# Expert rows gathered by two transfers from two tables instead of one from a joint table, with separate rings of six and ten

## The chip, the cores and the metric

The kernel runs on one core of one Trainium2 chip. The metric is device time in microseconds of one execution, the median of several runs. Engines: PE (TensorE), DVE (VectorE), ACT (ScalarE), POOL (GpSimd), SP (SyncE); "PEq" or "SPq" is an engine's sequencer. All tensors are float32.

## What is computed

One layer of a bidirectional backbone over 640 tokens (128 of a prompt, 512 of a sample, five blocks of 128) with width 1024: projections, forward and backward SSD and mLSTM scans, a gated merge with an output projection, and then a PEER expert stage, the part that is changed:

```
def peer_ffn(h, w_q, keys1, keys2, u_tab, v_tab):     # blocks of 128 tokens
    def block(xb):
        q = (xb @ w_q).reshape(128, 8, 2, 128)
        ...                                            # scores, two top-16, top-16 of the sums
        e = i1[ci // 16] * 128 + i2[ci % 16]           # (128 tokens, 8 heads, 16 experts)
        gate = softmax(sc)
        act = gelu(einsum('thkd,td->thk', u_tab[e], xb))
        return einsum('thk,thkd->td', gate * act, v_tab[e])
```

u_tab and v_tab have 16,384 rows of 1024 float32 (4 KB). Every token takes 16 experts in each of 8 heads, and needs of each its row of u_tab (for a dot product with the token) and its row of v_tab (to be added with a weight).

## The kernel before

`programme` (line 1765) runs three parts one after the other: modulation and normalisation, projection and the backward scans, then `experts` (line 1145), which holds the rest: for each of the five blocks the forward scan, the merge of the branches and the output projection, and the expert stage of the block before, woven together. Every engine has a program of its own there (`@block.sync`, `gpsimd`, `scalar`, `tensor`, `vector`), and the order in each comes from `interleave` (line 1221): it goes over heads m = -2 .. 39 and over eight groups n of a head; at each point it calls a step of the scan of the next block, a step of its merge, and `body(m, n)`, the expert work. The four engines other than POOL run this same list, in order, each waiting on semaphores for the others; on DVE the body comes before the scan and merge steps of the point, elsewhere behind them. Heads 0 to 29 or so have a scan and merge of a later block beside them, the last ten have none.

A **slot** is one expert of one head for 128 tokens: u = m * 16 + s, 640 slots in all. Its way through the engines:

- DVE `choose` and `number_of` (lines 1659, 1702) find the 16 expert numbers of head m two heads to one head ahead, and write `idx[:, h % 4, :]` and `gate` (lines 1718 to 1723, semaphore `chosen`). Before it overwrites an entry of four heads ago it waits for `diag_ready`.
- POOL (lines 1326 to 1333) has nothing else to do in this part: it issues one indirect DMA for each slot, which gathers for each of 128 partitions the row `idx` of `peer_uv`, u row and v row side by side, 8 KB a partition and 1 MB a slot, into `expert[:, u % 8, :]`. It waits for `slot_free`, so that the product of slot u - 8 is done.
- DVE `dot_pair` (line 1647) waits for slots 2n and 2n+1 to land, and for each multiplies the u half with the tokens and adds up (`tensor_tensor_reduce`, 128 x 1024, line 1654), then raises `dots_ready`.
- ACT `run` (line 1410): gelu, times gate, then a diagonal matrix `diag[:, u % 8, :]` for each of the two slots, then `diag_ready`.
- PE `products` (line 1531): for each slot two matmuls of 512 columns, diag times the v half, added up in `acc` over all 128 slots of a block; then `slot_free` goes up by one (line 1538).

PE also computes each head's queries from `w_head` (1 MB a head, loaded through ACT's queue in rows of 1 KB) and scores. SP loads what the scans and the merge need: `scratch_qkT` and `scratch_xbcT` (1 MB in rows of 512 B; line 723 issues the one that the prediction speaks of, and PE waits for it at line 821), projections, and twelve pieces of `w_out` a block (1 MB each).

The memory for gathered rows is `expert`, 8 slots x 8 KB = 64 KB a partition.

Of the kernel before, what the change touches and what calls it, by code (L numbers as in the profile page):

```python
# [5 lines left out]
P = 128  # L6
D = 1024
# [10 lines left out]
HP, TOPK = 8, 16  # L18
# [24 lines left out]
def bc_last(ap, n):  # L43

    shape = list(ap.shape) + [n]
    return ap.unsqueeze(len(ap.shape)).to_broadcast(shape)


def semaphores(nc, ctx, prefix=""):

    taken = []

    def sem(name):
        taken.append(nc.alloc_semaphore(prefix + name))
        return taken[-1]

    def give_back():
        nc.clear_and_free_semaphores(taken)
        nc.all_engine_barrier()

    ctx.callback(give_back)
    return sem
# [1073 lines left out]
ORDER = (0, 1, 2, 3, 4)  # L1136
HEADS = BLOCKS * HP
RING, GROUPS = 8, 8
SCAN_STEPS = 29
MERGE_FROM, MERGE_TO = 21, 62  # L1140
PIECE_AT = (34, 35, 37, 39, 41, 42, 44, 46, 48, 49, 51, 53)
# [3 lines left out]
def experts(nc, dr, t):  # L1145

    with ExitStack() as ctx:
        sb = lambda n, s, d=F32: ctx.enter_context(nc.sbuf_tensor("e_" + n, s, d))
        sem = semaphores(nc, ctx, "e_")

        expert = sb("expert", [P, RING, 2 * D])
        w_head, keys = sb("w_head", [P, KT, 2 * P]), sb("keys", [P, 2, P])
        xb = [sb(f"xb{i}", [P, D]) for i in range(2)]
        h2T, qT = sb("h2T", [P, KT, P]), sb("qT", [P, 2, P])
        x1, row_f, f, sq = sb("x1", [P, D]), sb("row_f", [P, D]), sb("f", [P, D]), sb("sq", [P, D], BF16)
# [7 lines left out]
        idx, gate = sb("idx", [P, 4, TOPK], U32), sb("gate", [P, 4, TOPK])  # L1163
# [30 lines left out]
        h2_turned, h2T_half, q_mm, q_moved, s_mm, S_moved, scored = (  # L1194
            sem("h2_turned"), sem("h2T_half"), sem("q_mm"), sem("q_moved"), sem("s_mm"), sem("S_moved"), sem("scored"))
        arg_ready, exp_ready, chosen = sem("arg_ready"), sem("exp_ready"), sem("chosen")
        in_slot, slot_free = [sem(f"in_slot{j}") for j in range(RING)], sem("slot_free")
        dots_ready, diag_ready = sem("dots_ready"), sem("diag_ready")
        f_mm, acc_free, ss_ready, ms_ready, root_ready, y_ready, y_out, x1_in, row_in = (
            sem("f_mm"), sem("acc_free"), sem("ss_ready"), sem("ms_ready"), sem("root_ready"), sem("y_ready"), sem("y_out"),  # L1200
# [20 lines left out]
        def interleave(scan, merge, prepare, body, finish, body_first=False):  # L1221
# [5 lines left out]
            for m in range(-2, HEADS):  # L1227
                for n in range(GROUPS):
# [4 lines left out]
                    if p < BLOCKS:  # L1233
                        if x < SCAN_STEPS:
                            scan(p - 1, x)
# [87 lines left out]

        @block.gpsimd
        def _(pool):
            for u in range(HEADS * TOPK):
                h, s = u // TOPK, u % TOPK
                if s == 0:
                    pool.wait_ge(chosen, h + 1)
                if u >= RING:  # L1330
                    pool.wait_ge(slot_free, u - RING + 1)
                nc.gpsimd.indirect_dma_start(expert[:, u % RING, :], None, dr["peer_uv"],  # L1332
                                             bass.IndirectOffsetOnAxis(idx[:, h % 4, s:s + 1], 0)).then_inc(in_slot[u % RING], 16)

        @block.scalar
        def _(act):
# [122 lines left out]
        def _(pe):  # L1459
# [71 lines left out]
            def products(m, n):  # L1531
                u = m * TOPK + 2 * n
                pe.wait_ge(diag_ready, m * GROUPS + n + 1)
                for j in range(2):
                    for c in range(2):
                        mm = nc.tensor.matmul(acc[:, c * 512:(c + 1) * 512], diag[:, (u + j) % RING, :],  # L1536
                                              expert[:, (u + j) % RING, D + c * 512:D + (c + 1) * 512], start=False, stop=False)
                    mm.then_inc(slot_free, 1)

            def body(m, n):  # L1540
# [34 lines left out]
        def _(dve):  # L1575
# [71 lines left out]
            def dot_pair(m, n):  # L1647
                p = m // HP
                if n == 0 and m >= 2:
                    dve.wait_ge(diag_ready, (m - 1) * GROUPS)  # L1650
                for j in range(2):
                    u = m * TOPK + 2 * n + j
                    dve.wait_ge(in_slot[u % RING], (u // RING) * 16 + 16)
                    nc.vector.tensor_tensor_reduce(expert[:, u % RING, 0:D], expert[:, u % RING, 0:D], xb[p % 2][:, :], 1.0, 0.0,  # L1654
                                                   ALU.mult, ALU.add, dots[:, m % 2, 2 * n + j:2 * n + j + 1])
                dve.drain()  # L1656
                dve.sem_inc(dots_ready, 1)
# [44 lines left out]
            def number_of(c, n):  # L1702
                if n == 0:
                    nc.vector.tensor_tensor(hot[:, :, :, :].rearrange("p c k j -> p (c k) j"), bc_last(flat(pickf[:, :, :]), TOPK),
                                            t["iota"][:, :].unsqueeze(1).to_broadcast([P, 2 * TOPK, TOPK]), ALU.is_equal)
                    dve.drain()
                    nc.vector.tensor_tensor(hot[:, :, :, :], hot[:, :, :, :], i16f[:, :, :].unsqueeze(2).to_broadcast([P, 2, TOPK, TOPK]),
                                            ALU.mult)
                    dve.drain()
                elif n == 1:  # L1710
                    nc.vector.tensor_reduce(number[:, :, :], hot[:, :, :, :], AX, ALU.add)
                    dve.wait_ge(exp_ready, c + 1)
                    nc.vector.tensor_reduce(total[:, 0:1], expo[:, :], AX, ALU.add)
                    dve.drain()
                    nc.vector.scalar_tensor_tensor(number[:, 0, :], number[:, 0, :], float(P), number[:, 1, :], ALU.mult, ALU.add)
                    nc.vector.reciprocal(total[:, 1:2], total[:, 0:1])
                    dve.drain()
                    if c >= 4:
                        dve.wait_ge(diag_ready, (c - 3) * GROUPS)
                    nc.vector.tensor_copy(idx[:, c % 4, :], number[:, 0, :])  # L1720
                    nc.vector.tensor_scalar(gate[:, c % 4, :], expo[:, :], total[:, 1:2], None, ALU.mult)
                    dve.drain()
                    dve.sem_inc(chosen, 1)
# [57 lines left out]
def cat(*a, axis=-1):  # L1781
    import numpy as np
    return np.concatenate(a, axis=axis)


def tiles(w, n=512):

    import numpy as np
    rows, columns = w.shape
    return np.ascontiguousarray(w.reshape(rows // P, P, columns // n, n).transpose(2, 1, 0, 3))  # L1790


def cols(v):

    import numpy as np
    v = v.reshape(*v.shape[:-1], v.shape[-1] // P, P)
    return np.ascontiguousarray(np.moveaxis(v, -1, 0))


def layout(i):  # L1800

    import numpy as np
    w = i["w_in"][0]
    z, xbc, dt, q, k, v, o, g, m = np.split(w, np.cumsum([1024, 2048, 32, 1024, 1024, 1024, 1024, 16]), axis=1)
    g = g.reshape(1024, 2, 2, 4).transpose(0, 2, 1, 3).reshape(1024, 16)
    out = {}
    out["x"] = cat(i["x_prompt"].reshape(1, 128, 1024), i["x_sample"].reshape(4, 128, 1024), axis=0)
    out["cvT"] = np.ascontiguousarray(np.moveaxis(cols(cat(i["c_ctx"][None], i["c"], axis=0)), 1, 2))
    out["w_mod"] = tiles(i["w_mod"][0])
    out["b_mod"] = i["b_mod"]  # L1810
    out["gain_rows"] = cat(*[i[n] for n in ("g_mix_pre", "g_mix_post", "g_ffn_pre", "g_ffn_post")])
    out["gains"] = cols(np.stack([i[n][0] for n in ("g_mix_pre", "g_mix_post", "g_ffn_pre", "g_ffn_post", "ssd_norm_g", "mlstm_norm_g")]))
    out["small_rows"] = cat(*[i[n].reshape(1, -1) for n in ("ssd_a_log", "ssd_dt_bias", "ssd_d", "mlstm_i_bias", "mlstm_f_bias", "state_mlstm_m")])
    out["w_big"] = tiles(cat(z, v, o, m, xbc, q, k))
    out["w_small"] = tiles(cat(dt, g), 48)[0]
    out["convT"] = cols(cat(i["conv_w"][0], i["conv_b"], axis=0))
    out["w_out3"] = np.stack([tiles(i[n][0], 1024)[0] for n in ("w_ssd_out", "w_mlstm_out", "w_out")])
    out["w_q"] = tiles(cat(i["peer_w_q"][0][:, 256:], i["peer_w_q"][0][:, :256]), 2048)[0]
    out["keysT"] = np.ascontiguousarray(np.stack([i["peer_keys1"][0].T, i["peer_keys2"][0].T], axis=1))
    out["peer_uv"] = cat(i["peer_u"][0], i["peer_v"][0])  # L1820
    out["state_ssd"] = np.ascontiguousarray(i["state_ssd"].reshape(2, 1024, 128).transpose(0, 2, 1))
    c = cat(i["state_mlstm_c"].reshape(2, 4, 2, 128, 256), i["state_mlstm_n"].reshape(2, 4, 2, 128, 1))
    out["state_c"] = np.ascontiguousarray(c.transpose(0, 3, 1, 2, 4)).reshape(2, 128, 8 * 257)
    return out
# [32 lines left out]
```

## Time and profile before

| | us |
|---|---|
| median of 3 runs | 3037.12 (3036.61 to 3040.8) |
| the profiled execution | 3036.9 |
| its span, first to last instruction | 3035.2 |
| first gather issued | 989.2 |
| last gather issued | 3003.5 |

The profile is one execution on the chip. "Busy" is time in instructions of an engine; digits are tenths of a slice of 1/40 of the span (75.9 us); DMA is the mean busy share of the core's 16 DMA engines. In the tables of stretches the columns are the stretch, its length, then each engine's busy time with the number of instructions, PE's granted clock as a share of full speed, the DMA share (it can exceed 1, as packets overlap) and GB/s. In a group by line, behind the first bar stand busy time and the mean of one instruction in ns, behind the second the engine's idle time just before such instructions and what ended most of it. In a timeline, the brackets hold the idle time before an instruction and what released it.

### The profile page before, as it was taken

The numbers are of one execution on the slowest core, as the hardware profiler recorded it, in microseconds if no ns is written. First come the engines' busy times: TensorE is split into PE (matmuls) and PEld (weight loads), VectorE is DVE, ScalarE is ACT, GpSimd is POOL, SyncE is SP. The second block draws the span as 40 slices with busy tenths as digits, with TensorE's granted clock in tenths as the row PEclk, the third lists the DMA queues.
The fourth block names the chain that finished last, engine by engine and source line by source line (L and its number), as shares of the span: only waits on it lengthen the run. The fifth ranks groups of instructions, "written<-read, shape, count | busy, mean of one in ns | idle before, by whom it ended". The sixth has DMA issues, their size and how long they took to land.

```text
span 3035.2 us, 26191 instructions
## 1 busy us (share of the span) xinstructions
PE 2576.9 (85%) x8280; PEld 1338.9 (44%) x8280; DVE 1527.3 (50%) x3674; ACT 906.9 (30%) x2428; POOL 756.3 (25%) x673
## 2 busy tenths in 40 slices
PE   7999999989956698968988888889697889888886
PEld 3555554444324453434544355444354434333332
DVE  1330022110013775658765666765676756766674
ACT  2100120000012242344432353432363424333332
POOL 0000000000000233333333323423342333443442
PEclk8999999999978899989999999989899999999999
DMA  5122334453354799999899998999998999999997
GB/s 205 72 109 90 104 120 168 157 186 117 116 204 161 295 421 406 410 365 406 326 421 403 423 364 323 413 420 411 376 390 323 421 412 412 424 424 423 424 417 296
DMA packets 226613, 937.70 MB, mean 309 GB/s; under 512 B 15990, under 2 KB 94070, under 8 KB 138664
## 3 DMA queue, kind: packets, MB, share of 16 engines
q0 software_dynamic: 97696, 694.72, 55.1%
q1 hardware_dynamic: 88218, 200.40, 18.3%
q10 hardware_dynamic: 40560, 40.90, 4.0%
q8 instruction: 65, 1.06, 0.1%
q14 instruction: 74, 0.61, 0.0%
HBM read 898.16 MB, written 37.81 MB: 308 GB/s over the span
## 4 chain that ended last, share of the span: by engine, by line
DMA 29%; PE 28%; DVE 5%; issue 4%; ACT 3%; POOL 1%; DVEq 1%; ACTq 0%; SPq 0%; POOLq 0%
PE e_acc L1536 16%; DMA e_expert<-in_peer_uv,e_idx 14%; DMA e_wb<-in_w_out 11%; PE e_B L1469 4%; DMA e_m<-scratch_qkT 4%; PE e_qs L1551 3%; DVE e_expert L1654 2%; PE e_A L1469 1%; ACT e_diag L1421 1%; POOL e_expert L1332 1%; DVEq L1656 1%; PE e_A L841 0%; ACT e_coef L1416 0%; PE e_B L827 0%; DMA e_m<-scratch_proj 0%
## 5 line engine op out<-in xcount | busy, mean ns | idle before, releaser
L1536 PE MATMUL e_acc<-e_expert,e_diag 128*128 128x512 f32 x2560 | 1184.9, 611 | 155.0 <-ACT e_diag L1421 154.1
L1332 POOL DMA_INDIRECT e_expert<-in_peer_uv,e_idx x640 | 737.8, 1153 | 1423.9 <-PE e_acc L1536 1234.4
L1654 DVE CUSTOM_DVE_ANT_0 e_expert<-e_expert,e_xb 128x1024 f32<-128x1024 f32 x640 | 777.7, 1224 | 490.8 <-DMA e_expert<-in_peer_uv,e_idx 472.2
L1536 PEld LDWEIGHTS e_acc<-e_expert,e_diag 128*128 128x128 f32 x2560 | 481.7, 194 | 771.2 <-issue 527.8
L512 PE MATMUL pj<-w_chunk,hT 128*128 128x512 f32 x800 | 353.9, 600 | 9.5 <-DMA w_chunk<-in_w_big 7.3
L1413 ACT ACTIVATE e_act<-e_dots 128x2 f32<-128x2 f32 x320 | 64.9, 203 | 732.6 <-DVEq L1656 727.0
L512 PEld LDWEIGHTS pj<-w_chunk,hT 128*128 128x128 f32 x800 | 152.9, 193 | 193.9 <-issue 190.9
L1421 ACT ACTIVATE e_diag<-ident,e_coef 128x128 f32<-128x128 f32 x640 | 221.9, 394 | 22.3 <-issue 0.4
L482 PE MATMUL pj<-hT,w_chunk 128*128 128x512 f32 x512 | 226.7, 596 | 0.0
L1469 PE MATMUL e_B<-e_wb,e_m 128*128 128x512 f32 x320 | 158.0, 642 | 34.3 <-DMA e_wb<-in_w_out 34.2
L1416 ACT ACTIVATE e_coef<-e_act,e_gate 128x1 f32<-128x1 f32 x640 | 154.1, 287 | 26.7 <-issue 6.3
L1551 PEld LDWEIGHTS e_qs<-e_h2T,e_w_head 128*128 128x128 f32 x1280 | 148.4, 192 | 9.8 <-issue 9.6
L1551 PE MATMUL e_qs<-e_h2T,e_w_head 128*128 128x128 f32 x1280 | 149.7, 275 | 0.0
L482 PEld LDWEIGHTS pj<-hT,w_chunk 128*128 128x128 f32 x512 | 95.5, 192 | 108.1 <-issue 108.1
L463 POOL DMA_DIRECT2D scratch_proj<-tile_out x10 | 8.6, 864 | 479.1 <-ACTq L554 479.1
L553 ACT COPY tile_out<-pj 128x512 f32<-128x512 f32 x50 | 29.4, 588 | 298.2 <-PE pj L512 298.2
L1469 PE MATMUL e_A<-e_wb,e_m 128*128 128x512 f32 x160 | 83.3, 671 | 41.4 <-DMA e_wb<-in_w_out 41.4
L1469 PEld LDWEIGHTS e_B<-e_wb,e_m 128*128 128x128 f32 x320 | 63.4, 205 | 122.6 <-issue 100.3
L1413 ACT ACT_TABLE_LOAD x72 | 92.4, 1283 | 1.8 <-issue 0.6
L607 DVE TENSOR_TENSOR mod_par<-pj,mod_par 2x512 f32<-2x512 f32 x8 | 5.4, 678 | 162.2 <-DMA mod_par<-in_gain_rows 124.2
L308 DVE COPY gt_sums<-pj 128x160 f32<-128x160 f32 x1 | 0.3, 324 | 143.2 <-PE pj L303 143.2
L1469 PEld LDWEIGHTS e_A<-e_wb,e_m 128*128 128x128 f32 x160 | 33.5, 215 | 86.0 <-DMA e_wb<-in_w_out 45.9
(369 smaller groups left out, 2123.4 us busy)
## 6 DMA issues: line engine op xcount, KB each, us to landing
e_wb<-in_w_out SPq DMA_DIRECT2D x60, 1024.0 KB
e_w_head<-in_w_q ACTq DMA_DIRECT2D x39, 1024.0 KB
w_chunk<-in_w_big SPq DMA_DIRECT2D x18, 2048.0 KB, 9.9
w_chunk<-in_w_mod SPq DMA_DIRECT2D x8, 2048.0 KB, 9.0
scratch_proj<-tile_out POOLq DMA_DIRECT2D x10, 1280.0 KB
e_expert<-in_peer_uv,e_idx POOLq DMA_INDIRECT x640
wm<-in_w_mod SPq DMA_DIRECT2D x4, 2048.0 KB, 20.4
e_m<-scratch_mod_rows SPq DMA_DIRECT2D x15, 512.0 KB
```

The costliest lines, as they stand in the source:

```text
L482: nc.tensor.matmul(pst[m][:, 0:LAT], w[:, j, k, m * P:(m + 1) * P], hT[:, k, P:TOK], start=(k == 0), stop=(k == KT - 1))
L512: last = nc.tensor.matmul(to, hT[:, k8, b * P:(b + 1) * P], w[:, n % 2, k8, :], start=(k8 == 0), stop=(k8 == KT - 1))
L553: nc.scalar.copy(big[:, n % 2, b * 512:(b + 1) * 512], unit_bank[k % 3])
L1332: nc.gpsimd.indirect_dma_start(expert[:, u % RING, :], None, dr["peer_uv"], bass.IndirectOffsetOnAxis(idx[:, h % 4, s:s + 1], 0)).then_inc ...
L1413: nc.scalar.activation(act_v[:, :], dots[:, m % 2, 2 * n:2 * n + 2], ACT.Gelu)
L1416: nc.scalar.mul(coef[:, j:j + 1], act_v[:, j:j + 1], gate[:, m % 4, 2 * n + j:2 * n + j + 1])
L1421: last = nc.scalar.mul(diag[:, (u + j) % RING, :], t["ident"][:, :], coef[:, j:j + 1])
L1469: last = nc.tensor.matmul(to, src[:, k * P:(k + 1) * P], wb[:, i % 2, k - 4 * part, :], start=(k == 0), stop=(k == KT - 1))
L1536: mm = nc.tensor.matmul(acc[:, c * 512:(c + 1) * 512], diag[:, (u + j) % RING, :], expert[:, (u + j) % RING, D + c * 512:D + (c + 1) * 512 ...
L1551: last = nc.tensor.matmul(qs[:, q * P:(q + 1) * P], w_head[:, k, q * P:(q + 1) * P], h2T[:, k, :], start=(k == 0), stop=(k == KT - 1))
L1654: nc.vector.tensor_tensor_reduce(expert[:, u % RING, 0:D], expert[:, u % RING, 0:D], xb[p % 2][:, :], 1.0, 0.0, ALU.mult, ALU.add, dots[:, ...
L1656: dve.drain()
```

## The change

The joint table `peer_uv` becomes two, `peer_u` and `peer_v`, and each slot is gathered by two indirect DMAs of 4 KB a partition: the u row into `down`, a ring of six, the v row into `up`, a ring of ten (together again 64 KB). POOL issues U of slot u, then V of slot u - 2. U of slot u waits for the dots of slot u - 6 (`dots_ready`, raised once for two slots), V of slot v for the product of slot v - 10 (`slot_free`). DVE waits for U alone (`in_u`); PE now waits itself for V (`in_v`), for each slot. The ring of `diag` stays at eight. The wait before `idx` is overwritten becomes one for `slot_free`.

```diff
 RING, GROUPS = 8, 8
+RING_U, RING_V, BEHIND = 6, 10, 2
...
-        expert = sb("expert", [P, RING, 2 * D])
+        down, up = sb("down", [P, RING_U, D]), sb("up", [P, RING_V, D])
...
-        in_slot, slot_free = [sem(f"in_slot{j}") for j in range(RING)], sem("slot_free")
+        in_u, in_v, slot_free = [sem(f"in_u{j}") for j in range(RING_U)], [sem(f"in_v{j}") for j in range(RING_V)], sem("slot_free")
...
         @block.gpsimd
         def _(pool):
+            def rows_up(u):
+                h, s = u // TOPK, u % TOPK
+                if u >= RING_V:
+                    pool.wait_ge(slot_free, u - RING_V + 1)
+                nc.gpsimd.indirect_dma_start(up[:, u % RING_V, :], None, dr["peer_v"],
+                                             bass.IndirectOffsetOnAxis(idx[:, h % 4, s:s + 1], 0)).then_inc(in_v[u % RING_V], 16)
+
             for u in range(HEADS * TOPK):
                 h, s = u // TOPK, u % TOPK
                 if s == 0:
                     pool.wait_ge(chosen, h + 1)
-                if u >= RING:
-                    pool.wait_ge(slot_free, u - RING + 1)
-                nc.gpsimd.indirect_dma_start(expert[:, u % RING, :], None, dr["peer_uv"],
-                                             bass.IndirectOffsetOnAxis(idx[:, h % 4, s:s + 1], 0)).then_inc(in_slot[u % RING], 16)
+                if u >= RING_U:
+                    pool.wait_ge(dots_ready, (u - RING_U) // 2 + 1)
+                nc.gpsimd.indirect_dma_start(down[:, u % RING_U, :], None, dr["peer_u"],
+                                             bass.IndirectOffsetOnAxis(idx[:, h % 4, s:s + 1], 0)).then_inc(in_u[u % RING_U], 16)
+                if u >= BEHIND:
+                    rows_up(u - BEHIND)
+            for u in range(HEADS * TOPK - BEHIND, HEADS * TOPK):
+                rows_up(u)
...
                 for j in range(2):
+                    pe.wait_ge(in_v[(u + j) % RING_V], ((u + j) // RING_V) * 16 + 16)
                     for c in range(2):
                         mm = nc.tensor.matmul(acc[:, c * 512:(c + 1) * 512], diag[:, (u + j) % RING, :],
-                                              expert[:, (u + j) % RING, D + c * 512:D + (c + 1) * 512], start=False, stop=False)
+                                              up[:, (u + j) % RING_V, c * 512:(c + 1) * 512], start=False, stop=False)
                     mm.then_inc(slot_free, 1)
...
-                    dve.wait_ge(in_slot[u % RING], (u // RING) * 16 + 16)
-                    nc.vector.tensor_tensor_reduce(expert[:, u % RING, 0:D], expert[:, u % RING, 0:D], xb[p % 2][:, :], 1.0, 0.0,
+                    dve.wait_ge(in_u[u % RING_U], (u // RING_U) * 16 + 16)
+                    nc.vector.tensor_tensor_reduce(down[:, u % RING_U, :], down[:, u % RING_U, :], xb[p % 2][:, :], 1.0, 0.0,
                                                    ALU.mult, ALU.add, dots[:, m % 2, 2 * n + j:2 * n + j + 1])
...
                     if c >= 4:
-                        dve.wait_ge(diag_ready, (c - 3) * GROUPS)
+                        dve.wait_ge(slot_free, (c - 3) * TOPK)
...
-    out["peer_uv"] = cat(i["peer_u"][0], i["peer_v"][0])
+    out["peer_u"], out["peer_v"] = i["peer_u"][0], i["peer_v"][0]
```

## Rows read from the trace of the kernel before

**Rows 1.** The page: busy time by engine, and DMA in forty slices.

```profile
PE 2576.9 (85%) x8280; PEld 1338.9 (44%) x8280; DVE 1527.3 (50%) x3674; ACT 906.9 (30%) x2428; POOL 756.3 (25%) x673
...
DMA  5122334453354799999899998999998999999997
GB/s 205 72 109 90 104 120 168 157 186 117 116 204 161 295 421 406 410 365 406 326 421 403 423 364 323 413 420 411 376 390 323 421 412 412 424 424 423 424 417 296
```

**Rows 2.** Table of stretches: the four blocks with a scan beside the experts.

```profile
989.00:1400.00 411.00, 335.95 (x1135) 184.83 (x1134) 270.34 (x669) 157.10 (x425) 143.22 (x123) 0.91 0.95 382
1400.00:1830.00 430.00, 364.51 (x1208) 195.31 (x1207) 287.22 (x705) 171.10 (x462) 148.14 (x131) 0.94 0.96 389
1830.00:2260.00 430.00, 363.38 (x1220) 197.15 (x1219) 286.90 (x707) 170.72 (x461) 146.69 (x129) 0.93 0.96 388
2260.00:2600.00 340.00, 287.44 (x898) 148.78 (x897) 226.27 (x546) 123.69 (x338) 119.43 (x104) 0.95 0.97 395
```

**Rows 3.** Table of stretches, gathers alone (line 1332): last ten heads, one lean head.

```profile
core 0: us, POOL busy (x), PEclk, DMA share, GB/s
2584.00:3004.00 420.00, 187.87 (x160) 0.96 1.01 422
2222.00:2265.00 43.00, 19.70 (x16) 1.00 1.00 395
```

**Rows 4.** Groups by line of the page: product, gather, dot.

```profile
L1536 PE MATMUL e_acc<-e_expert,e_diag 128*128 128x512 f32 x2560 | 1184.9, 611 | 155.0 <-ACT e_diag L1421 154.1
L1332 POOL DMA_INDIRECT e_expert<-in_peer_uv,e_idx x640 | 737.8, 1153 | 1423.9 <-PE e_acc L1536 1234.4
L1654 DVE CUSTOM_DVE_ANT_0 e_expert<-e_expert,e_xb 128x1024 f32<-128x1024 f32 x640 | 777.7, 1224 | 490.8 <-DMA e_expert<-in_peer_uv,e_idx 472.2
```

**Rows 5.** Timeline: gathers on POOL and the dots beside them on DVE.

```profile
991.87 0.94 POOL L1332 DMA_INDIRECT e_expert<-in_peer_uv,e_idx  x1 [0.30 <-issue]
...
2704.42 1.23 DVE L1654 CUSTOM_DVE_ANT_0 e_expert<-e_expert,e_xb 128x1024 f32<-128x1024 f32 x1 [0.16 <-issue]
...
2704.83 1.63 POOL L1332 DMA_INDIRECT e_expert<-in_peer_uv,e_idx  x1 [0.78 <-PE e_acc L1536]
...
2712.67 0.94 POOL L1332 DMA_INDIRECT e_expert<-in_peer_uv,e_idx  x1 [3.47 <-PE e_acc L1536]
2712.70 1.23 DVE L1654 CUSTOM_DVE_ANT_0 e_expert<-e_expert,e_xb 128x1024 f32<-128x1024 f32 x1 [1.58 <-DMA e_expert<-in_peer_uv,e_idx]
...
2724.77 1.22 DVE L1654 CUSTOM_DVE_ANT_0 e_expert<-e_expert,e_xb 128x1024 f32<-128x1024 f32 x1
...
2724.96 1.84 POOL L1332 DMA_INDIRECT e_expert<-in_peer_uv,e_idx  x1 [0.52 <-PE e_acc L1536]
```

**Rows 6.** DMA queues, 2940 to 3000 us: packets, MB, share of 16 engines.

```profile
DMA packets 3485, 25.41 MB, mean 424 GB/s; under 512 B 384, under 2 KB 384, under 8 KB 384
...
q0 software_dynamic: 3482, 25.38, 100.9%
```

**Rows 7.** DMA queues, 840 to 850 us: one store of POOL, 320 rows of 4 KB.

```profile
DMA packets 336, 1.31 MB, mean 131 GB/s; under 512 B 16, under 2 KB 16, under 8 KB 336
...
q0 software_dynamic: 336, 1.31, 31.9%
```

**Rows 8.** Timeline of the end: last gather, and the dot that its landing releases.

```profile
3003.52 0.93 POOL L1332 DMA_INDIRECT e_expert<-in_peer_uv,e_idx  x1 [0.30 <-issue]
...
3015.90 1.23 DVE L1654 CUSTOM_DVE_ANT_0 e_expert<-e_expert,e_xb 128x1024 f32<-128x1024 f32 x1 [1.20 <-DMA e_expert<-in_peer_uv,e_idx]
```

**Rows 9.** Timeline of a stop in the third block.

```profile
1841.56 0.37 SPq L723 DMA_DIRECT2D e_m<-scratch_qkT  x1
...
1869.91 1.97 PE L821 MATMUL e_A<-ident,e_m 128*128 128x128 f32 x8 [13.90 <-DMA e_m<-scratch_qkT]
...
1883.33 0.93 POOL L1332 DMA_INDIRECT e_expert<-in_peer_uv,e_idx  x1 [27.27 <-PE e_acc L1536]
```

**Rows 10.** Table of stretches: the two stops of that block.

```profile
1846.00:1868.00 22.00, 9.54 (x22) 3.72 (x20) 13.12 (x29) 3.66 (x11) 6.61 (x6) 0.80 1.03 408
1868.00:1880.00 12.00, 10.09 (x74) 9.86 (x75) 5.58 (x9) 2.40 (x4) 0.00 (x0) 0.79 0.09 27
2194.00:2208.00 14.00, 14.00 (x67) 10.06 (x66) 5.02 (x11) 7.95 (x17) 2.90 (x4) 0.88 0.43 142
```

**Rows 11.** DMA queues, 1846 to 1868 us.

```profile
q0 software_dynamic: 1073, 7.74, 83.7%
q1 hardware_dynamic: 2179, 1.23, 18.8%
```

## The prediction

> **What bounds the kernel now.** I read the page first. From the slice in which the gathers start (989 us) to the end, the DMA digits are nearly all 9 and the rate stands at 410 to 425 GB/s, while PE, the busiest engine over the whole span, is at 85% and POOL at 25% [rows 1]. So the question for this stage is bytes, and who feeds the DMA engines. Next the table by stage: in the three blocks that carry a scan beside the experts, the DMA share is 0.95 to 0.97, the GB/s 382 to 395 [rows 2]; where it is saturated the share reads 1.01 to 1.03, because packets overlap a little. Taking 1.02 as full, idle DMA time is 0.07 x 411 + 0.06 x 430 + 0.06 x 430 + 0.05 x 340 = 98 us. That is all that any better buffering could recover. The last stage has none: 160 gathers (one a slot of 1 MB) in 420 us at share 1.01, which is 2.63 us a slot, head weights included [rows 3].
>
> The groups by line show who waits: POOL stands 1234 us for PE to free a slot, so it issues far fewer gathers than it could; DVE waits 472 us for gathers to land [rows 4]. This is the picture of a queue that is always full, with an issuing engine that has time. The change keeps the bytes and the bytes of buffer (6 x 4 KB + 10 x 4 KB = 8 x 8 KB) and doubles the work of the engine that has time.
>
> **Part 1: POOL's issue, twice a slot.** One gather costs POOL 0.94 us plus 0.30 us to the next when nothing holds it [rows 5]: 1.24 us, so 2.48 a slot after the change. But the mean is 1.15 us over the kernel [rows 4] and 187.87 / 160 = 1.174 in the last stage [rows 3]. The reason stands in the timeline: a gather that starts while VectorE is inside a dot (1.22 us, two SBUF operands) lasts until the dot ends and then its normal time. 2704.83 started 0.41 after a dot and took 1.63; 2724.96 started 0.19 after one and took 1.84; 2712.67 started just before one and took 0.94 [rows 5]. Bounds for a slot: none of these hold-ups, 2.48; as many a slot as now (the dots a slot stay the same), 2.48 + 0.234 = 2.71; as many per issue as now, 2 x (1.174 + 0.30) = 2.95. I take 2.85, in the upper half, since any wait that still stops POOL now also costs. Against 2.63 for DMA this makes POOL the slower of the two. The Trainium skill (SBUF — State Buffer, Who interferes with whom) says that a two-input VectorE instruction contends with GpSimd's reads but not with its writes, and infers that descriptor generation needs the writes, so that such an instruction doesn't stall DMA issue. By that inference a slot would stay at 2.48 and the sum would be that of the second rival; the rows above speak against it here, since these gathers are held by just such an instruction.
>
> **Part 2: packets of 4 KB for 8 KB.** In the last 60 us, queue 0 moved 3482 packets, 384 of them semaphore writes, at 100.9% of 16 engines: 968.6 / 3098 = 0.3127 us for 8 KB [rows 6]. POOL's own stores of 4 KB rows took 51.0 / 320 = 0.1595 us each [rows 7]. A slot has 128 rows over 16 engines: 8 x 0.3127 = 2.50 us before, 16 x 0.1595 = 2.55 after. So +0.05 us a slot, +32 us over 640 slots if DMA stays the bound everywhere. Bounds: 0 (the share runs over 1 by overlap) to 0.08 (0.05 and as many semaphore writes again). The Trainium skill (DMA: Bandwidth & Descriptors, Bandwidth) gives some 10.5 ns a packet; by that estimate 81,920 more packets over 16 engines would be 54 us, where the rows say 6.3 ns and 32 us.
>
> **Part 3: the last stage** (heads 30 to 39). 160 slots x 2.85 = 456 against 420: +36 us. Now the last gather is issued at 3003.52 and lands at 3015.90, 12.4 us later, behind a full queue, then dot, coefficient and product [rows 8]. With POOL the slower there is no queue: the last transfer is a row of products, which needs no dot. I take 12 of these us back (bounds 3 and 15). Net +24.
>
> **Part 4: the blocks with scans**, eight heads in 427 us each, 3.75 of them. Two heads of eight are as lean as the last stage (16 gathers in 43 us [rows 3]): at 45.6 they lose 3 each, +6. Four are held by DMA with scan rows and output weights beside the gathers (share 1.02): +0.05 x 64 = 3, and 3 more where stretches of the two bounds alternate. The other two have a stop. The load of scratch_qkT is issued at 1841.56, PE stands for it until 1869.91, POOL has 27.27 us of idle time before its gather at 1883.33 [rows 9], and the DMA share falls to 0.09 for 12 us, then to 0.43 in the like stretch at 2194 [rows 10]. While queue and load share the engines (22 us), queue 0 has 83.7% and queue 1 18.8% of the time: 1073 packets against 2179 in all, the load's small packets taking turns with 8 KB ones until the queue is dry [rows 11]. With halves, a turn costs the load 0.16 instead of 0.31 us. When VectorE and PE both stand, U is issued to slot u+5 and V to u+3, ten halves where there were eight full slots; ten halves are 80 packets an engine, 80 x (0.1595 + 0.030) = 15 us, where 64 x (0.3127 + 0.030) were 22 (0.188 x 352 / 2179 = 0.030 us a packet of queue 1 [rows 11]); with the load's other 48 packets an engine the load is through some 6 us earlier. Gain 6 a stop; bounds 0 and 10. Loss: 15 gathers of refill at 2.85 instead of 2.48, 5.6 a stop. With packets, both heads together +1. A block: 6 + 6 + 1 = 13, times 3.75 = +49.
>
> **Part 5: what costs nothing.** The PE waits for in_v, 1280 of them: PE is idle 155 us before these products [rows 4], and V follows U by two slots, 5.7 us, about the time of a pair of dots and ACT's coefficients; if the cover goes, the product waits for V, with ten slots of room behind it. The idx wait moved from diag_ready to slot_free asks for products four heads back. POOL's wait for dots_ready stands in front of the V transfer two slots back and of everything PE needs: covered while VectorE is less than about 6 us late, since U rows return after 6 x 2.85 = 17 us and need 3 for the issue, 2.5 for two dots, and to land an amount that no row shows: at least the 1.3 of their bytes, at most the 12.4 behind a full queue [rows 8], taken as 5 with a short queue. Above that see the fourth case.
>
> **Sum.** +24 + 49 = +73 on the profiled execution's own 3036.9 us (span 3035.2), which is the median of the runs shown (3037.12) to 0.01%: 3110 us.
>
> **The cases.**
> 1. POOL's issue is the bound where DMA was (above): 3110, own range 3070 to 3160. For it: 2 x 1.474 against 2.63 in the rows of the same stage. Against it: hold-ups may go with dots instead of issues. Chance 0.59.
> 2. POOL stays hidden at 2.5 to 2.6 a slot and only packets cost: +32 less 3 at the end, 3066 (3045 to 3080). Chance 0.16. The skill's inference on VectorE and descriptor writes would lead here.
> 3. Faster: the two rings bridge the stops. U is freed at the dot, not at the product, and ten V slots let PE be late by 17 halves (21 us) instead of 6 slots (15 us). The place is the stops of rows 9 and 10, the price at most 98 us. With half recovered: -49 + 32 - 3 = -20, 3017. It decides only if POOL's pitch is under 2.6 a slot, and if over a third of the idle DMA time goes. Against it: VectorE stands in the same stops, and the U ring is shorter than the old one. Chance 0.11.
> 4. Ring U is too short: a POOL stopped for a dot issues neither half. The ten halves at a stop are three slots, 7.4 us, less than before, and the load comes no sooner: two stops, +15, a block 28, times 3.75 = 105. Last stage at 3.0 a slot: 60 - 12 = 48. Together +153, 3190 (3160 to 3250). Chance 0.12.
> 5. Gains and costs cancel, or POOL's time hides wholly: within 0.2%. Chance 0.02.
>
> **Numbers.** 0.2% (6 us) is about what a measurement of this kernel can tell from no change. Faster: nearly all of case 3, 0.11. Same: case 5 and edges of 2 and 3, 0.05. Slower: 0.84. The range goes from 3040, under case 2's low end, to 3200, taking in most of case 4; outside are case 3 and the tail of case 4, about 0.17.
>
> **What would show it.** Right: 1280 gathers of POOL, mean 1.1 to 1.2 us, POOL near 50% busy over the span and over 75% in the last stage; its idle time before gathers small and split between dots and products; the DMA share in the last stage at 0.93 to 0.97 instead of 1.01; last ten heads in 450 to 475 us; queue 0 at 0.16 us a packet. Wrong: share still 1.01 there (case 2), idle stretches near 1868 shorter by half (case 3), POOL waiting over 200 us on VectorE (case 4).

## The result and the profile after

The changed kernel takes 3117.26 us (median of 4 runs, 3103.41 to 3122.88) against 3037.45 (median of 4: the three runs given above and one more): a ratio of 1.0254, with a 95% interval of 1.0219 to 1.0288. It is slower by 80 us, where 3110 was forecast.

From the page of the changed kernel, span and busy time by engine, then DMA in forty slices, which answer to [rows 1]:

```profile
span 3116.4 us, 27151 instructions
...
PE 2633.0 (84%) x8280; PEld 1354.3 (43%) x8280; DVE 1524.1 (49%) x3674; ACT 903.2 (29%) x2428; POOL 1395.8 (45%) x1313
...
DMA  4222334534265999989999979999989999999997
GB/s 200 87 89 88 101 129 161 201 125 156 98 234 200 346 396 414 413 332 352 389 415 416 412 273 371 406 416 416 364 294 383 415 416 400 384 385 368 355 344 292
```

POOL's busy time rose from 756 to 1396 us; no other engine has more instructions (PE's same 8280 take 56 us more, at a slightly lower clock). The loss is easiest to see at the end: in the six slices before the last one the rate falls from the 412 to 424 GB/s of before to 344 to 400, while the DMA digits still read 9. The groups by line, which answer to [rows 4] (behind the second bar: idle time before the group, and what ended most of it):

```profile
L1549 PE MATMUL e_acc<-e_up,e_diag 128*128 128x512 f32 x2560 | 1240.4, 629 | 229.4 <-ACT e_diag L1433 93.2
L1340 POOL DMA_INDIRECT e_down<-in_peer_u,e_idx x640 | 683.4, 1068 | 650.0 <-DVEq L1669 327.8
L1667 DVE CUSTOM_DVE_ANT_0 e_down<-e_down,e_xb 128x1024 f32<-128x1024 f32 x640 | 772.3, 1225 | 410.2 <-DMA e_down<-in_peer_u,e_idx 321.7
L1331 POOL DMA_INDIRECT e_up<-in_peer_v,e_idx x640 | 693.9, 1084 | 224.9 <-issue 174.3
```

The 1234 us that POOL used to stand for products have gone. In their place it works, and it stands 328 us for dots, in 95 stops (DVEq L1669 raises dots_ready). The longest of them in the timeline:

```profile
1828.21 0.94 POOL L1340 DMA_INDIRECT e_down<-in_peer_u,e_idx  x1 [10.96 <-DVEq L1669]
```

Of the 328 us, 300 lie in the first 30 heads and 27 in the last ten.

The table of stretches, cut where head 30 begins (columns as in the rows ahead of the prediction):

```profile
989.00:2610.00 1621.00, 1374.49 (x4437) 726.90 (x4437) 1057.60 (x2601) 616.23 (x1672) 1035.83 (x958) 0.93 0.97 382
2610.00:3090.00 480.00, 363.27 (x948) 166.40 (x946) 281.54 (x665) 145.69 (x454) 337.42 (x319) 0.89 0.97 370
```

Before, these two stretches took 1595 us (989.23 to 2584.12) and 420. The 30 heads beside scans lost 26 us, the last ten heads 60 to the cut (64 to the last gather, 3094.28), and the end gave some 10 back: 26 + 64 - 10 = 80.

In the last stage POOL's account closes by itself: 337.4 us in gathers, 319 gaps of 0.30 make 95.7, together 433 of 480. That is 2.71 us a slot in issue, and 0.29 in waits. PE's mean granted clock falls there from 0.96 [rows 3] to 0.89, but PE is still idle for 117 of the 480 us, so it is not the engine that bounds this stage.

### The profile page after: what moved, and what is told of

It reads as the page before. It is cut to its first block, busy times and chain, and to the rows that moved or that the text cites. A ratio compares the mean times of both kernels' runs of the same rounds, so it can differ in the third digit from the quotient of the medians.

```text
span 3116.4 us, 27151 instructions
## 1 busy us (share of the span) xinstructions
PE 2633.0 (84%) x8280; PEld 1354.3 (43%) x8280; DVE 1524.1 (49%) x3674; ACT 903.2 (29%) x2428; POOL 1395.8 (45%) x1313
## 3 DMA queue, kind: packets, MB, share of 16 engines
q8 instruction: 66, 1.08, 0.1%
## 4 chain that ended last, share of the span: by engine, by line
PE 20%; DMA 15%; POOL 10%; issue 9%; another core or an unknown queue 7%; DVE 6%; ACT 5%; DVEq 1%; ACTq 1%; SPq 0%; POOLq 0%
PE e_acc L1549 12%; DMA e_up<-in_peer_v,e_idx 7%; DMA e_down<-in_peer_u,e_idx 5%; POOL e_up L1331 5%; POOL e_down L1340 5%; DVE e_down L1667 2%; PE e_qs L1564 2%; PE e_B L1481 2%; DMA e_m<-scratch_qkT 1%; DMA e_wb<-in_w_out 1%; ACT e_diag L1433 1%; ACT e_mg L901 1%; DVEq L1669 1%; ACT L1425 1%
## 5 line engine op out<-in xcount | busy, mean ns | idle before, releaser
L1549 PE MATMUL e_acc<-e_up,e_diag 128*128 128x512 f32 x2560 | 1240.4, 629 | 229.4 <-ACT e_diag L1433 93.2
L1340 POOL DMA_INDIRECT e_down<-in_peer_u,e_idx x640 | 683.4, 1068 | 650.0 <-DVEq L1669 327.8
L1667 DVE CUSTOM_DVE_ANT_0 e_down<-e_down,e_xb 128x1024 f32<-128x1024 f32 x640 | 772.3, 1225 | 410.2 <-DMA e_down<-in_peer_u,e_idx 321.7
L1549 PEld LDWEIGHTS e_acc<-e_up,e_diag 128*128 128x128 f32 x2560 | 488.2, 199 | 893.6 <-issue 672.3
L1331 POOL DMA_INDIRECT e_up<-in_peer_v,e_idx x640 | 693.9, 1084 | 224.9 <-issue 174.3
L1564 PE MATMUL e_qs<-e_h2T,e_w_head 128*128 128x128 f32 x1280 | 176.2, 287 | 71.1 <-issue 70.8
L1564 PEld LDWEIGHTS e_qs<-e_h2T,e_w_head 128*128 128x128 f32 x1280 | 164.3, 201 | 89.3 <-issue 88.9
L1481 PE MATMUL e_B<-e_wb,e_m 128*128 128x512 f32 x320 | 146.9, 604 | 7.7 <-DMA e_wb<-in_w_out 7.7
L482 PEld LDWEIGHTS pj<-hT,w_chunk 128*128 128x128 f32 x512 | 95.7, 192 | 108.4 <-issue 108.4
L1447 ACT COPY e_qT<-e_qs 128x256 f32<-128x256 f32 x40 | 14.9, 372 | 358.6 <-DMA x<-in_x 190.9
```

What stands on the lines that cost most here:

```text
L482: nc.tensor.matmul(pst[m][:, 0:LAT], w[:, j, k, m * P:(m + 1) * P], hT[:, k, P:TOK], start=(k == 0), stop=(k == KT - 1))
L1331: nc.gpsimd.indirect_dma_start(up[:, u % RING_V, :], None, dr["peer_v"], bass.IndirectOffsetOnAxis(idx[:, h % 4, s:s + 1], 0)).then_inc(in ...
L1340: nc.gpsimd.indirect_dma_start(down[:, u % RING_U, :], None, dr["peer_u"], bass.IndirectOffsetOnAxis(idx[:, h % 4, s:s + 1], 0)).then_inc( ...
L1481: last = nc.tensor.matmul(to, src[:, k * P:(k + 1) * P], wb[:, i % 2, k - 4 * part, :], start=(k == 0), stop=(k == KT - 1))
L1564: last = nc.tensor.matmul(qs[:, q * P:(q + 1) * P], w_head[:, k, q * P:(q + 1) * P], h2T[:, k, :], start=(k == 0), stop=(k == KT - 1))
L1667: nc.vector.tensor_tensor_reduce(down[:, u % RING_U, :], down[:, u % RING_U, :], xb[p % 2][:, :], 1.0, 0.0, ALU.mult, ALU.add, dots[:, m % ...
```

## The experiments

Throughout, "blocks" is the time from the first gather to the U or joint gather that opens head 30, "last ten" from there to the last such gather. The rows of the blocks all begin at 989 us, while the first gather falls between 987.5 and 992.5 us, so a row can differ from the length in the text by up to 3.5 us. Each run was profiled once; lengths of stretches are those of that one execution.

**Both transfers on the old terms.** Rings of eight and eight, V directly behind U, both after the product of slot u - 8.

```diff
-RING_U, RING_V, BEHIND = 6, 10, 2
+RING_U, RING_V, BEHIND = 8, 8, 0
...
-                if u >= RING_V:
-                    pool.wait_ge(slot_free, u - RING_V + 1)
...
-                    pool.wait_ge(dots_ready, (u - RING_U) // 2 + 1)
+                    pool.wait_ge(slot_free, u - RING_U + 1)
```

> Two transfers a slot, but both wait as the one did before: rings of eight and eight, U and V of slot u issued one behind the other once the product of slot u - 8 is done. Theory POOL (the second issue is the cost: 2 x 1.36 = 2.72 us a slot against 2.63 before, and every wait on top): 3090 to 3150 us, as slow as the change or slower, POOL again about 1400 us busy. Theory ring (the ring of six and its wait for dots are the cost): it falls to 3060 to 3080, the price of packets alone.

Measured: 3086.16 us, ratio 1.0163 (1.0142 to 1.0184).

```profile
2586.00:3055.00 469.00, 357.33 (x951) 163.94 (x950) 281.21 (x659) 145.95 (x451) 357.91 (x319) 0.93 0.99 376
```

Just under the range of the POOL theory and over that of the ring theory. The last ten heads cost 469 us with no ring of six in them, 49 more than before; the blocks are at 1598, 3 more than before. So the issue costs its 50 us, but the change loses another 31 somewhere.

**Rings of eight and eight, waits as changed.**

```diff
-RING_U, RING_V, BEHIND = 6, 10, 2
+RING_U, RING_V, BEHIND = 8, 8, 2
```

> The changed kernel with rings of eight and eight instead of six and ten, waits otherwise as changed. Theory POOL: POOL's issue time of the last stage (426 of 480 us) stays, its waits (54 us) go in part: 3085 to 3115. Theory ring: the waits for dots (328 us over the kernel) go for the most part and the time falls to 3050 to 3080. If the ten V slots are what counts instead, it gets slower than 3125.

Measured: 3051.18 us, ratio 1.0052 (1.0030 to 1.0074). The groups of its two gathers on its page, and its two stretches:

```profile
L1340 POOL DMA_INDIRECT e_down<-in_peer_u,e_idx x640 | 703.4, 1099 | 398.0 <-issue 190.3
L1331 POOL DMA_INDIRECT e_up<-in_peer_v,e_idx x640 | 712.0, 1112 | 371.8 <-issue 176.9
```

```profile
989.00:2558.00 1569.00, 1347.84 (x4431) 717.14 (x4430) 1055.42 (x2589) 617.09 (x1669) 1067.90 (x958) 0.95 1.01 395
2558.00:3022.00 464.00, 355.25 (x949) 158.38 (x948) 284.27 (x667) 147.20 (x456) 342.73 (x319) 0.93 0.99 381
```

The ring theory gets most of the time: same issues, same packets, same memory, and 66 us less than six and ten. POOL now stands for dots in 33 stops of 62 us together instead of 95 of 328, and 154 us for products. Against six and ten, 50 of the 66 us come back in the blocks and 16 in the last ten heads. But these remain at 464, 45 more than before: that part is POOL's issue, and rings of seven and nine (462) or eight and ten (465, both below) leave it too. And the blocks are at 1570, which is 24 us **less** than in the kernel before, at a DMA share of 1.01 where it had 0.96 [rows 2].

This run and the one on the old terms have the same rings, packets and issues. They differ only in the waits (U for the dots instead of the product) and in V going two slots behind U, and that is worth 35 us, 27 of them in the blocks.

**The issue alone.** The kernel before, with a second gather of 16 bytes a partition for every slot.

```diff
+                nc.gpsimd.indirect_dma_start(tiny[:, u % RING, :], None, dr["peer_tiny"],
+                                             bass.IndirectOffsetOnAxis(idx[:, h % 4, s:s + 1], 0)).then_inc(in_tiny[u % RING], 16)
...
                     dve.wait_ge(in_slot[u % RING], (u // RING) * 16 + 16)
+                    dve.wait_ge(in_tiny[u % RING], (u // RING) * 16 + 16)
...
+    out["peer_tiny"] = np.ascontiguousarray(i["peer_u"][0][:, 0:4])
```

> The kernel before, with a second gather a slot of 16 bytes a partition from a small table (16 us of bytes at most over the whole kernel); ring, waits and the 8 KB gather as before. Theory POOL: the issue alone brings most of the change's loss, 3085 to 3150. Theory packets or ring: 3040 to 3065, since neither the 4 KB packets nor the ring of six is there.

Measured: 3112.68 us, ratio 1.0237 (1.0195 to 1.0278).

```profile
989.00:2621.00 1632.00, 1363.38 (x4449) 726.41 (x4449) 1067.24 (x2611) 619.79 (x1674) 1109.28 (x960) 0.94 0.98 382
2621.00:3086.00 465.00, 349.30 (x944) 160.68 (x942) 280.56 (x656) 145.78 (x450) 351.90 (x319) 0.93 0.98 379
```

An issue that brings next to no bytes costs 45 us in the last ten heads, the same as a real half row with rings of eight and eight. In the blocks it costs 35, where the run on the old terms, with the same waits and as many issues but two 4 KB rows, cost 3. The two differ in the packets (8 KB and 16 B against twice 4 KB) and in that the dots here wait for the second transfer; this run can't say which of the two makes the 32 us between them.

**Half the bytes, both forms.** The changed kernel with rows of 2 KB, and the kernel before with rows of 4 KB in its one transfer. Both leave half of each expert's products out: in the first the upper halves of the u and v rows, in the second the whole v row, are zeros.

```diff
-                nc.gpsimd.indirect_dma_start(down[:, u % RING_U, :], None, dr["peer_u"],
+                nc.gpsimd.indirect_dma_start(down[:, u % RING_U, 0:512], None, dr["peer_u"],
...
-                nc.gpsimd.indirect_dma_start(up[:, u % RING_V, :], None, dr["peer_v"],
+                nc.gpsimd.indirect_dma_start(up[:, u % RING_V, 0:512], None, dr["peer_v"],
```

> The changed kernel with rows of 2 KB instead of 4 KB (the second halves of the rings are zero): half the gathered bytes, the same issues. Theory POOL: the last stage can't go under 2.66 us a slot, 425 us, so the whole stays at 3030 to 3100. Theory DMA (packets, a queue that is still full): the last stage falls to PE's and DVE's pace, about 370 us or less, and the whole under 2980.

```diff
-                nc.gpsimd.indirect_dma_start(expert[:, u % RING, :], None, dr["peer_uv"],
+                nc.gpsimd.indirect_dma_start(expert[:, u % RING, 0:D], None, dr["peer_uv"],
```

> The kernel before with rows of 4 KB instead of 8 KB in its one transfer (the v halves are zero): half the bytes, one issue a slot. DMA is the bound of the kernel before by the prediction, so the last ten heads fall from 420 us to PE's and DVE's pace, under 380, and the whole to 2870 to 2960. With the half-byte version of the two transfers at 3035, a difference of 75 us or more would be POOL's issue alone.

Measured: 3035.39 us (ratio 0.9995, 0.9969 to 1.0021) with two transfers, 2673.58 (0.8806, 0.8783 to 0.8828) with one. The last ten heads, with two transfers:

```profile
2542.00:3014.00 472.00, 358.63 (x937) 161.19 (x938) 273.25 (x648) 145.82 (x453) 361.42 (x318) 0.92 0.67 195
```

and with one:

```profile
2324.00:2644.00 320.00, 313.30 (x941) 154.75 (x940) 273.27 (x656) 144.83 (x447) 190.37 (x160) 0.99 0.85 287
```

This is the clearest pair. With two transfers, taking half the bytes away leaves the last ten heads at 472 us instead of 480, with the DMA engines at 0.67: bytes are not their bound. With one transfer they drop from 420 to 320, to PE's pace (313 of 320 busy), well under the range I had given: the kernel before was bound by DMA, as the prediction read it, in the blocks too (1595 to 1334).

**More slots.** Eight and ten (8 KB more a partition), seven and nine (the same 64 KB), and the kernel before with nine joint slots (8 KB more).

```diff
-RING_U, RING_V, BEHIND = 6, 10, 2
+RING_U, RING_V, BEHIND = 8, 10, 2
```

> Rings of eight and ten (8 KB more of memory than the change). Theory POOL and ring of six: the U ring is cured by eight slots; two more V slots bring little: 3035 to 3055, like rings of eight and eight (3051). If V slots matter (POOL waits 168 us for products there), 3010 to 3030.

```diff
-RING_U, RING_V, BEHIND = 6, 10, 2
+RING_U, RING_V, BEHIND = 7, 9, 2
```

> The changed kernel with rings of seven and nine: the memory of six and ten and of eight and eight. From 3117 at six/ten and 3051 at eight/eight. If POOL's stop for the dots of a pair is a matter of the U ring's depth, the step lies between, 3060 to 3095. If V slots below ten cost as much as U slots give, it stays near 3110.

```diff
-RING, GROUPS = 8, 8
+RING, GROUPS = 9, 8
```

> The kernel before with nine joint slots instead of eight (8 KB more of memory; the ring of diagonals is nine too). If depth of buffer is what the stops want, each stop starves the DMA 2.5 us later: some 11 stops, 3037 - 27 = 3010 us at best. If the queue being full in front of the loads is what makes the stops, more depth brings nothing: 3030 to 3040.

Measured: eight and ten 3034.06 us (ratio 0.9995, 0.9981 to 1.0010), seven and nine 3045.47 (1.0024, 1.0010 to 1.0038), nine joint slots 3037.44 (1.0004, 0.9994 to 1.0015). With ten V slots in both, U slots going from six to eight, with 8 KB more memory, are worth 83 us, which puts eight and ten 1 us under the first of its ranges. Seven, with nine V slots and no more memory, already give 72 of it: that fell below my range, since I had expected a slope between six and eight and it is a step. For the joint ring a ninth slot is worth nothing: the stops there do not come from one slot too few.

**The parts put together.** Two transfers where scans run beside, one where POOL is the bound, in the same 64 KB: eight slots, halves U and V.

```diff
-RING_U, RING_V, BEHIND = 6, 10, 2
+RING_U, RING_V, BEHIND, SPLIT = 8, 8, 2, 480
...
-        down, up = sb("down", [P, RING_U, D]), sb("up", [P, RING_V, D])
+        expert = sb("expert", [P, RING, 2 * D])
+        down, up = expert[:, :, 0:D], expert[:, :, D:2 * D]
...
-            for u in range(HEADS * TOPK):
+            for u in range(SPLIT):
...
+            for u in range(SPLIT, HEADS * TOPK):
+                h, s = u // TOPK, u % TOPK
+                if s == 0:
+                    pool.wait_ge(chosen, h + 1)
+                pool.wait_ge(slot_free, u - RING + 1)
+                nc.gpsimd.indirect_dma_start(expert[:, u % RING, :], None, dr["peer_uv"],
+                                             bass.IndirectOffsetOnAxis(idx[:, h % 4, s:s + 1], 0)).then_inc(in_u[u % RING], 16)
...
-                    pe.wait_ge(in_v[(u + j) % RING_V], ((u + j) // RING_V) * 16 + 16)
+                    if u + j < SPLIT:
+                        pe.wait_ge(in_v[(u + j) % RING_V], ((u + j) // RING_V) * 16 + 16)
```

> Two transfers a slot in heads 0 to 29 with rings of eight and eight and the changed waits, one 8 KB transfer a slot as before in heads 30 to 39, in the same memory as before. If the split pays beside the scans and costs only where POOL is the bound, the parts add up: heads 0 to 29 as in the run with rings of eight and eight (1569 us against 1595 before), the last ten as before (419 against 464): about 3037 - 26 = 3011 us. If the stages are coupled, or the split pays nowhere, 3037 or more.

Measured: 3010.80 us, ratio 0.9912 (0.9895 to 0.9930).

```profile
989.00:2560.00 1571.00, 1352.15 (x4434) 717.74 (x4433) 1059.57 (x2604) 618.41 (x1674) 1065.85 (x961) 0.95 1.01 394
2560.00:2980.00 420.00, 339.29 (x938) 155.87 (x936) 277.20 (x653) 144.89 (x447) 186.38 (x160) 0.96 1.01 420
```

From the first gather the blocks take 1570 us, the last ten heads 420: each stage brings its own time along, and the sum beats both kernels. Two variations. With heads 4 and 5 of each block gathered by one transfer too (`u < 480 and u // 16 % 8 not in (4, 5)`):

> As the hybrid (3011 us), but heads 4 and 5 of each block, which have no stop, are gathered by one transfer too. With rings of eight and eight these heads took about 55 and 48 us against 47 to 50 and 41 to 45 before. If the loss is local, four times some 8 us come back: 2980 to 3000. If POOL only carries the time over into the next head, 3005 to 3020.

Measured: 3017.13 us, ratio 0.9932 (0.9917 to 0.9947), no better than the hybrid: it fell where the time is only carried over into the next head, and heads within a block did not add up. With nine slots instead of eight:

> The hybrid (two transfers in heads 0 to 29, one in heads 30 to 39) with nine slots instead of eight, 8 KB more of memory. Two more V slots beside eight U slots gave 3051 to 3034, so if depth helps the split part as it did there, 2995 to 3005; one joint slot more gave nothing in the kernel before (3037), so if it is like that, 3008 to 3015 as the hybrid of eight.

Measured: 3003.68 us, ratio 0.9902 (0.9883 to 0.9921), 7 us under the hybrid of eight. That lies in the first of the two ranges, but with intervals that overlap it does not settle whether depth helps here.

## Why the prediction was right, and where it was not

The time (3117 in a range of 3040 to 3200, forecast 3110), the sign and the bound of the last stage came out. That the sum is only 7 us off is luck in good part. It had +24 for the last ten heads with the end and +49 for the blocks, measured are +54 and +26, and the two misses offset each other. Its reason was POOL's doubled issue alone. With rings of eight and eight that costs 45 us in the last ten heads, while the blocks give back 24 and the end 6. The other 66 us come from the ring of six, for which the sum had nothing.

One of the signs that the prediction named for being wrong came true: POOL waiting over 200 us on VectorE (328), the sign of case 4. Of the signs for being right, the number of gathers, the DMA share of the last stage (0.97) and 0.16 us a packet came out, and POOL's 45% of the span was near the 50% named. The mean gather (1.07 and 1.08 us, named 1.1 to 1.2), POOL's share of the last stage (337 of 480 us, 70%, named over 75%) and the last ten heads (480 us, named 450 to 475) were missed.

**What bounded before: right.** Half the bytes with one transfer took 364 us off; the same with two transfers took 82.

**Part 1, POOL's issue: right, and one of its bounds was met.** Measured are 2 x (337.4 / 319 + 0.30) = 2.71 us a slot, the bound "as many hold-ups a slot as now"; 2.85 had been taken. That it is this bound is partly chance: the same sum gives 2.75 with eight and eight, 2.84 on the old terms and 2.87 with half the bytes. The mechanism is still there: the gather of this timeline starts 0.28 us after a dot and lasts until 0.8 us behind its end. Of the 1280 gathers 445 start inside a dot, and the median one of these ends 0.81 us behind it.

```profile
3088.21 1.22 DVE L1667 CUSTOM_DVE_ANT_0 e_down<-e_down,e_xb 128x1024 f32<-128x1024 f32 x1 [1.30 <-DMA e_down<-in_peer_u,e_idx]
3088.49 1.75 POOL L1331 DMA_INDIRECT e_up<-in_peer_v,e_idx  x1 [2.54 <-DMA s_turned<-scratch_qkT]
```

The Trainium skill (SBUF — State Buffer, Who interferes with whom) has a two-input VectorE instruction contend with a GpSimd instruction that reads SBUF, which fits these gathers, as they read their indices there; its inference that DMA issue is spared does not hold for them.

**Part 2, packets: right.** In a saturated stretch without other loads (2650 to 2670 us) and in one of POOL's pace with a stop of 3.35 us for dots (2990 to 3010), queue 0 shows packets, MB and share:

```profile
q0 software_dynamic: 2292, 8.34, 102.3%
...
q0 software_dynamic: 1622, 5.93, 85.6%
```

The first is 418 GB/s against 424 before, 1.4%, where 2% was expected; two packets of 4 KB take 2 x 0.1607 us against 0.3127, 8.7 ns more, where the rows of before gave 6.3.

The 10.5 ns of the Trainium skill (DMA: Bandwidth & Descriptors, Bandwidth) are the time of a whole 4 KB transfer shared out over its 64 packets. They are not one engine's time for one more packet, so the 54 us that the prediction worked out from them, divided by 16 engines, do not follow.

**Part 3, the last stage: the term was too small.** Forecast 456 us less 12 at the end, measured 484 less 10. POOL's issue is 433 of 480; the other 47 are waits (its stops for dots make 27 us there, those for products 14), where 0.14 a slot had been allowed and 0.29 came.

**Part 5, ring U's wait at no cost: the step that failed.** It was put at nothing as long as VectorE was less than 6 us late, with case 4 (0.12) for the rest. It was not covered: POOL stood 95 times and 328 us for dots, up to 11 us at a time. At 57 of the 95 stops (240 us) the rows had landed and VectorE came late. At the other 38 (88 us) VectorE had itself just stood over 0.5 us for the rows of that pair, so there the landing was late, which had been put at 5 us. Two more U slots bring 83 us. So the 80 us of the change are, in the same memory, about 14 for doubled issue net of what the split gains (eight and eight against before) and about 66 for the split at six and ten. This is the mechanism of case 4, which had a chance of 0.12 and a time of 3190.

**Part 4, the blocks: right in sign, for another reason.** Forecast +49, measured +26, of which the ring of six is 50 (1621 against 1570) and everything else is a gain of 24. The load that makes a stop does come sooner, by 6 to 13 us where 6 was thought: in the second to fourth block PE ran 16, 15 and 22 us after its issue, where it had been 28 each time. In the third block it was issued at 1863.67 and PE ran at 1878.83 [rows 9].

```profile
1863.67 0.37 SPq L723 DMA_DIRECT2D e_m<-scratch_qkT  x1
...
1878.83 1.10 PE L821 MATMUL e_A<-ident,e_m 128*128 128x128 f32 x8 [1.45 <-issue]
```

But here it is not that the load took turns with shorter packets of a full queue. POOL had just stood for dots, and the gathers' queue ran dry while the load was under way (queues from 1864 to 1870 us; before, 83.7% against 18.8% [rows 11]):

```profile
q0 software_dynamic: 269, 0.99, 44.3%
q1 hardware_dynamic: 1455, 0.74, 41.8%
```

With rings of eight and eight the two queues together fill the engines (75.2% and 27.1% from 1830 to 1848 us), and PE ran 18 to 20 us after the issue.

So there is a gain of the kind of case 3 too: with U slots enough, the blocks get shorter, and the waits as changed are what shortens them (1598 to 1570 with the same rings). That idle DMA time is filled is argued from the share (0.96 to 1.01), and the share alone proves little: on the old terms it reads 1.00 in blocks as long as before. Case 3 was priced at half of 98 us, 49; with eight and eight the blocks gain 24 net of packets and doubled issue. I had taken the cases as rivals. Three of them were at work at once: POOL's issue in the last ten heads, the ring of six for the most part in the blocks, and the gain of the split under it.

What stays open: why the ring of six is a step and not a slope, and why the load comes sooner. The shorter packet is not needed for it: with 8 KB rows and the tiny second gather PE ran 14, 12 and 32 us after the issue, and with 4 KB rows 14 us at the soonest. What the shorter packet brings to the blocks was not separated.

## What to carry to other kernels

When one transfer is cut in two, first multiply the issuing engine's whole pitch (duration, gap and what holds it up) by the new count and compare it with the time of the bytes: here 2.71 us against 2.63, and the idle time that POOL showed before told nothing of it. Add what still stops that engine, as nothing hides it any more: here 0.29 us a slot, more than the difference in pitch. When a buffer is split by the lifetimes of its parts, the part that is freed first still needs depth for the lateness of the engine that frees it, as an issuing engine that stands for it issues nothing of the other part either. Where stages of one kernel have different bounds, choose the form of the transfer by stage: the two forms' stage times simply added up here, while those of single heads did not.

## What was not expected of the hardware

**A DMA share near 1 with a short queue.** In the last ten heads the share read 0.97 at 370 GB/s, where before 1.01 went with 422. In the stretch of 85.6% above a 4 KB packet took on average (0.856 x 320 us) / (1622 - 175 semaphore packets) = 0.189 us instead of 0.161: packets show longer where the queue is fed just in time, and there the share overstates how full it is. GB/s is the safer column.

**PE issuing one head's 32 small products in up to 20 us.** Before, these took 3.7 us in every head:

```profile
2817.70 3.73 PE L1551 MATMUL e_qs<-e_h2T,e_w_head 128*128 128x128 f32 x32
```

After, in ten of the 40 heads they took over 5 us, in five of the last ten 15 to 20:

```profile
2865.78 2.51 PE L1564 MATMUL e_qs<-e_h2T,e_w_head 128*128 128x128 f32 x21
2869.33 0.27 PE L1564 MATMUL e_qs<-e_h2T,e_w_head 128*128 128x128 f32 x1 [1.05 <-issue]
2870.75 0.37 PE L1564 MATMUL e_qs<-e_h2T,e_w_head 128*128 128x128 f32 x1 [1.16 <-issue]
2871.51 0.55 PE L1564 MATMUL e_qs<-e_h2T,e_w_head 128*128 128x128 f32 x1 [0.39 <-issue]
2873.64 0.37 PE L1564 MATMUL e_qs<-e_h2T,e_w_head 128*128 128x128 f32 x1 [1.57 <-issue]
```

The starts lie multiples of 0.71 us apart, with nothing shown that PE waits for. ACT then stands 24 us for the queries, VectorE 9 to 14 for ACT, and POOL for VectorE: one of the ways in which the ring of six was found short. It happened most in kernels with two transfers and V rings of nine or ten (eight heads with seven and nine, ten with eight and ten, eleven with half the bytes), little with eight V slots (three heads in both runs) and in the three hybrids (two or three heads, three in the one with nine slots), in one head where only the tiny second gather was added, and never with one joint transfer. What causes it was not tried.
